# Activation tables loaded ahead of waits, and an expert group's gate product, diagonals and rows moved later, in a two-layer mixer and PEER kernel

## The chip, the cores and the metric

One core of one Trainium2 chip. The metric is the device time of one execution in microseconds (us). TensorE is called PE, VectorE DVE, ScalarE ACT, GpSimd POOL; SP issues the plain loads.

## The reference, cut to what matters

The input is 1024 tokens of 1024 features in fp32. Two layers are run; each is a mixer (an SSD state scan, four heads of stick-breaking attention over all earlier tokens, a short convolution) followed by PEER: every token picks 64 of 16384 experts and adds up their values.

```python
for i in range(DEPTH):                       # 2 layers
    h = rmsnorm(x, norm1_w[i])
    x = x + hybrid_mixer(h, w_in[i], ...)    # projections, convs, SSD scan, attention, w_out
    h = rmsnorm(x, norm2_w[i])
    x = x + peer_ffn(h, peer_w_q[i], peer_sub_keys[i], peer_u[i], peer_v[i])
return rmsnorm(x, final_norm_w)

# peer_ffn, per block of 128 tokens: 4 heads x 16 experts = 64 per token
ue = u[ex]                                                            # gathered rows
act = jax.nn.gelu(jnp.einsum('btd,bthkd->bthk', hx, ue), approximate=False)
out = jnp.einsum('bthk,bthkd->btd', gx * act, v[ex])                  # gx: softmax gate
```

In the attention each head needs sigmoid(-z) and sigmoid(z) of the scores z, a running product along the keys, and then weights times values.

## The kernel before, in words

The tokens are cut into 8 blocks of 128, so the two layers make 16 blocks `n`. Blocks are handled in the nine `GROUPS` [0], [1], [2, 3], [4, 5], ... [14, 15]. Each group has a front and a back. The front is `early(g)` (norm, eleven projection chunks, convolutions) and `mix(g)` (SSD scan, attention heads, output projection, second norm, query projection, keys, top 16, which gives the expert numbers `idx` and the gates `gate`). The back is the 64 expert rows per block, 1024 rows `s` in all, in 256 groups of four rows, `q = s // 4`. The front of group g runs interleaved with the back of group g-1.

The order on each engine is written when the program is built. Every part is a generator that yields a time and then emits its instructions, and `merge` always takes the part with the smallest time. The times of the front are constants such as `F_E1`, `F_N2`, `F_ST2`; row s of the back stands at `step_time(s)`, so "a step" below means one row. Engines wait for each other by semaphores.

One group of four rows goes round like this.

- POOL gathers the four rows (L362), 1 MB each, into four of the ten slots of `ring`; each slot holds an expert's u in its first half and its v in the second.
- DVE takes a dot product per row, `dots<-ring,H` (L662).
- ACT turns four dots into `gel` with Gelu (L885), which needs its own activation table. `tables()` (L680) loads a table when another one stands in the engine.
- DVE's `weights(q)` multiplies `gel` by `gate` into `wgt` (L628), and adds the fourth row's value, times its weight, to `XB` (L635).
- ACT builds three diagonal matrices `diag` from `wgt` (L894). PE's `add_row` uses them to add the other three rows to `acc`, two matmuls a row (L1158). A finished row frees its slot, on which POOL waits for the next gather.

After a block's 64 rows, DVE's `finish` adds `acc` to `XB` (L642), ACT stores the block, and in the second layer `final` (L648) applies the last norm.

In the attention heads PE computes the scores into `pA` (L1052 to L1056), ACT takes the two sigmoids (L806, L807, table SIG), DVE runs the product scan (L526) and the difference (L530), PE turns the weights (L1069), ACT copies them out of `pB` (L818), and PE multiplies by the values (L1081). The heads use the width W of all earlier tokens, up to 1024. Ln, Exp and Square of the norms use the table LOG, Silu uses SIL; Copy is used under any table.

Before, `weights(q)` and ACT's `diag` stand at step 4q+4, PE adds rows 4q and 4q+1 at step 4q+4 and row 4q+2 at 4q+5.

Of the kernel before, what the change touches and what calls it, by code (L numbers as in the profile page):

```python
# [15 lines left out]
NB = SEQ // P  # L16
# [8 lines left out]
TOTAL = ITEMS * SLOTS  # L25
# [77 lines left out]
def build(nc, x, w_all, keys, pk_in, rows_in, norm2, fnorm, norm1, dtw_in, peer, stream, out):  # L103
    with ExitStack() as ctx:
# [262 lines left out]
        def _(dve):  # L367
# [281 lines left out]
                    op1=ALU.mult).then_inc(s_fin, 1)  # L649

            def back():
                for s in range(TOTAL + 8):
                    yield step_time(s)
                    n, k = divmod(s, SLOTS)
                    if s % 4 == 0 and 0 < s <= TOTAL:
                        weights(s // 4 - 1)
                    if s < TOTAL:
                        dve.wait_ge(s_land[s % RING], 16 * (s // RING + 1))
                        if k == 0:
                            dve.wait_ge(s_h2, n + 1)  # L660
                        u = ring[:, s % RING, 0:D]
                        dve.tensor_tensor_reduce(u, u, H[:, n % 3, :], 1.0, 0.0, ALU.mult, ALU.add,  # L662
                                                 dots[:, k:k + 1]).then_inc(s_dot, 1)
                    if k == 3 and n > 0:
                        finish(n - 1)
                    if k == 6 and n > NB:
                        final(n - 1)

            dve.wait_ge(s_pool, 1)
# [3 lines left out]
        def _(act):  # L673
# [3 lines left out]
            def tables(name):  # L677

                if loaded[0] != name:
                    act.preload_act_table_set(name)  # L680
                    loaded[0] = name
# [14 lines left out]
            def early(g):  # L696
# [4 lines left out]
                for i, n in enumerate(seqs):  # L701
                    xs = AR[4 + i]
                    yield base + F_N + 0.012 * i
                    act.wait_ge(s_xe[i], 16 * (g + 1 if i == 0 else g - 1))
                    if i == 0 and g > 0:
                        chunk_used(act, ("w3", g - 1))
                    if n > 0:
                        act.wait_ge(s_hTr, 2 * n)
                    then(act.activation(hTx[:, :, i * P:(i + 1) * P], xs.rearrange("p (c t) -> p c t", c=KT),
                                        ACT.Square, scale=D ** -0.5, accum_out=ss[:, 0:1]))  # L710
                    then(root(ss[:, 1:2], ss[:, 0:1]))
                    act.activation(xs, xs, ACT.Copy, scale=ss[:, 1:2]).then_inc(s_xn, 1)  # L712
# [10 lines left out]
                    evict("x", pre[:, 2 * c:2 * c + 2, 3:3 + T], two((pD, pC)[c % 2]))  # L723
                for c in range(2):
                    yield base + F_E1 + D_E1 * (3 + c + 0.9)
                    act.wait_ge(s_pj, 12 * g + 3 + c + 1)
                    if c == 0 and seqs[0] >= 3:
                        act.wait_ge(s_dot, SLOTS * (seqs[0] - 2))
                    tables(SIL)
                    evict("z", gates(g)[:, 0:nb, c * CC:(c + 1) * CC], tok((pC, pD)[c]), ACT.Silu)  # L730
                yield base + F_E1 + D_E1 * 4.95
                xbcT = conv_out(g)
                act.wait_ge(s_cpre, g + 1)
                tables(SIL)
                for i in range(6):
                    ins = act.activation(xbcT[:, i, 0:T], xbcT[:, i, 0:T], ACT.Silu,
                                         bias=pk[:, L, CB + i:CB + i + 1])
# [10 lines left out]
                    act.wait_ge(s_prod, g)  # L748
                evict("sc", prod[:, :, 2:2 + T], pv)
                yield base + F_E1 + D_E1 * 5.95  # L750
                act.wait_ge(s_sp, g + 1)
                tables(LOG)
                d8 = lambda j: dts[:, j, 0:nb, :]
                then(act.activation(d8(1), d8(0), ACT.Abs))
                then(act.activation(d8(1), d8(1), ACT.Exp, scale=-1.0))
# [16 lines left out]
            def mix(g):  # L772
# [4 lines left out]
                for i, n in enumerate(seqs):  # L777
                    f, u = ssm_times(g)[i]
                    at = base + f
                    yield at + 0.25 * u  # L780
                    act.wait_ge(s_seg, n + 1)
                    tables(LOG)
                    act.activation(dts[:, 5, i, :], dts[:, 4, i, :], ACT.Exp)
                    act.activation(cd[:, :], cd[:, :], ACT.Exp)
                    act.activation(AR[2], AR[2], ACT.Exp).then_inc(s_L, 1)
                    yield at + 0.84 * u
                    act.wait_ge(s_ys, n + 1)
                    then(act.activation(AR[3][:, 0:512], y_ssm, ACT.Square, scale=512 ** -0.5,
                                        accum_out=ss[:, 2:3]))
                    then(root(ss[:, 3:4], ss[:, 2:3]))  # L790
                    act.activation(y_ssm, y_ssm, ACT.Copy, scale=ss[:, 3:4]).then_inc(s_yn, 1)

                def heads():
                    for (n, h, W), (f, d) in zip(head_widths(g), head_times(g)):
                        hb = NH_SB * n + h
                        yield base + f + 0.15 * d
                        act.wait_ge(s_z, hb + 1)
                        if h == 0 and n == seqs[0]:
                            act.wait_ge(s_ynT, last(g) + 1)
                            if g > 0:  # L800
                                act.wait_ge(s_idx, seqs[0])
                                act.wait_ge(s_gate, seqs[0])
                        if h >= 2 or n > seqs[0]:
                            act.wait_ge(s_wTp, hb - 1)
                        tables(SIG)
                        act.activation(AR[h % 2][:, 0:W], pA[:, 0:W], ACT.Sigmoid, scale=-1.0)  # L806
                        act.activation(AR[2 + h % 2][:, 0:W], pA[:, 0:W], ACT.Sigmoid).then_inc(s_sig, 1)  # L807

# [18 lines left out]

                for i, n in enumerate(seqs):
                    yield base + F_N2 + 0.013 * i
                    act.wait_ge(s_x2, 4 * (g + 1))  # L830
                    act.wait_ge(s_pv, NH_SB * (last(g) + 1))
                    if i:
                        act.wait_ge(s_h2, n)
                    then(act.activation(AR[1], XB[:, n % 4, :], ACT.Square, scale=D ** -0.5,
                                        accum_out=ss[:, 4:5]))
                    root(ss[:, 5:6], ss[:, 4:5]).then_inc(s_rs2, 1)
# [16 lines left out]
                                   ACT.Copy).then_inc(s_sc, 1)  # L853
                for i, n in enumerate(seqs):
                    yield base + F_ST2 + D_BLK * i + 0.075
                    act.wait_ge(s_gd, n + 1)
                    tables(LOG)
                    act.activation(gate[:, n % 4, :, :], gate[:, n % 4, :, :], ACT.Exp).then_inc(s_ge, 1)

            def merged(*parts):  # L860
# [13 lines left out]
                    act.dma_start(stream[n * P:(n + 1) * P, :], XB[:, n % 4, :]).then_inc(s_stored[n % 4], 16)  # L874

            def back():
                for s in range(TOTAL + 10):
                    yield step_time(s)
                    n, k = divmod(s, SLOTS)
                    if s % 4 == 3 and s < TOTAL:  # L880
                        act.wait_ge(s_dot, s + 1)
                        if s // 4 >= 16:
                            act.wait_ge(s_wgt, s // 4 - 15)
                        tables(GEL)
                        act.activation(gel[:, k - 3:k + 1], dots[:, k - 3:k + 1], ACT.Gelu).then_inc(s_gel, 1)  # L885
                    if s % 4 == 0 and 0 < s <= TOTAL:
                        q = s // 4 - 1
                        c0 = 4 * q % SLOTS
                        act.wait_ge(s_wgt, q + 1)
                        for j in range(3):  # L890
                            r = 3 * q + j
                            if r >= RD:
                                act.wait_ge(s_vused, r - RD + 1)
                            act.activation(diag[:, r % RD, :], ident[:, :], ACT.Copy,  # L894
                                           scale=wgt[:, c0 + j:c0 + j + 1]).then_inc(s_diag, 1)
                    if k == 4 and 0 < n <= NB:
                        store(n - 1)
                    if k == 4 and n > NB:
                        act.wait_ge(s_xo, n)
                        then(act.activation(H[:, (n - 1) % 3, :], XB[:, (n - 1) % 4, :], ACT.Square,  # L900
                                            scale=D ** -0.5, accum_out=smP[:, 0:1]))
                        root(smP[:, 1:2], smP[:, 0:1]).then_inc(s_fr, 1)
                    if k == 8 and n > NB:
                        store(n - 1)

            act.wait_ge(s_pool, 1)
# [3 lines left out]
        def _(pe):  # L910
# [250 lines left out]
                mm.then_inc(s_vused, 1)  # L1161

            def back():
                for s in range(4, TOTAL + 2):
                    yield step_time(s)
                    q = s // 4 - 1
                    if s % 4 == 0:
                        add_row(4 * q)
                        add_row(4 * q + 1)
                    if s % 4 == 1:  # L1170
                        add_row(4 * q + 2)

            pe.wait_ge(s_pool, 1)
# [43 lines left out]
```

## Time and profile before

| | before |
|---|---|
| median of 3 runs | 3991.53 us (3991.04 to 4002.32) |
| the profiled execution's own time | 3993.68 us |
| its span | 3991.9 us |
| PE busy | 3147.1 us (79%) |
| DVE busy | 2547.5 us (64%) |
| ACT busy | 1058.8 us (27%) |
| POOL busy | 1147.5 us (29%) |
| mean granted clock of PE | 0.881 of full |
| DMA | 1282.43 MB, mean 321 GB/s |

No engine is busy throughout: the shares are means over stages with different limits. [...]

### The profile page before, as it was taken

How to read it: one execution, taken by the hardware profiler on the slowest of the kernel's cores; microseconds unless marked ns; L12 is line 12 of the kernel's file. 1: busy time of each engine (PE TensorE's matmuls, PEld its weight loads, DVE VectorE, ACT ScalarE, POOL GpSimd, SP SyncE). 2: the span in 40 equal slices, each digit the busy share in tenths (PEclk: the TensorE clock that was granted, in tenths of full speed). 3: DMA queues.
4: the chain of work that ended last, by engine and by line, in shares of the span. 5: the costliest groups of instructions: out<-in, count | busy, mean ns of one | idle time of the engine just before them, and what ended most of it. 6: DMA issues, size and time to landing. Idle time of an engine off the chain costs nothing. (4 is left out here: it accounts for less than half of the span.)

```text
span 3991.9 us, 33876 instructions
## 1 busy us (share of the span) xinstructions
PE 3147.1 (79%) x11216; PEld 1973.4 (49%) x11216; DVE 2547.5 (64%) x5477; ACT 1058.8 (27%) x2117; POOL 1147.5 (29%) x1039
## 2 busy tenths in 40 slices
PE   7586888678785988959787797878878598895766
PEld 6454555455363654636454463545536365462222
DVE  2565454676658766586657766577665876659665
ACT  2131222222422224212322233213242223422111
POOL 0131111123332233222333233332323233233443
PEclk9788888889897998979888898988989799897888
DMA  5597766498897987979998898979979798797998
GB/s 224 223 379 283 284 240 250 166 368 342 317 357 298 356 341 270 347 291 372 358 342 325 331 351 330 361 292 364 350 290 358 289 366 343 263 351 304 407 421 349
DMA packets 181036, 1282.43 MB, mean 321 GB/s; under 512 B 21120, under 2 KB 21376, under 8 KB 27904
## 3 DMA queue, kind: packets, MB, share of 16 engines
q0 software_dynamic: 147456, 1073.81, 69.5%
q1 hardware_dynamic: 31104, 198.07, 12.5%
q10 hardware_dynamic: 2304, 8.39, 0.5%
q8 instruction: 92, 1.51, 0.1%
q14 instruction: 80, 0.66, 0.0%
HBM read 1271.80 MB, written 8.39 MB: 321 GB/s over the span
## 5 line engine op out<-in xcount | busy, mean ns | idle before, releaser
L1158 PE MATMUL acc<-ring,diag 128*128 128x512 f32 x3072 | 1633.0, 681 | 573.2 <-ACT diag L894 509.8
L362 POOL DMA_INDIRECT ring<-in_peer,idx x1024 | 1145.1, 1118 | 2814.4 <-PE acc L1158 2427.3
L662 DVE CUSTOM_DVE_ANT_0 ring<-ring,H 128x1024 f32<-128x1024 f32 x1024 | 1227.3, 1220 | 191.9 <-DMA ring<-in_peer,idx 184.9
L1158 PEld LDWEIGHTS acc<-ring,diag 128*128 128x128 f32 x3072 | 651.1, 220 | 1359.5 <-issue 759.0
L680 ACT ACT_TABLE_LOAD x296 | 379.8, 1283 | 748.3 <-DVE dots L662 542.5
L934 PE MATMUL pD<-hTx,wst 128*128 128x256 f32 (+1 forms) x1536 | 350.1, 386 | 30.7 <-ACT kT L715 20.9
L934 PEld LDWEIGHTS pD<-hTx,wst 128*128 128x128 f32 x1536 | 293.6, 203 | 98.3 <-ACT kT L715 28.2
L635 DVE SCALAR_TENSOR_TENSOR XB<-ring,wgt,XB 128x1024 f32<-128x1024 f32 x256 | 328.9, 1285 | 10.1 <-DVE wgt L628 1.2
L885 ACT ACTIVATE gel<-dots 128x4 f32<-128x4 f32 x256 | 52.4, 205 | 964.6 <-DVE dots L662 963.1
L894 ACT ACTIVATE diag<-ident,wgt 128x128 f32<-128x128 f32 x768 | 251.8, 392 | 154.9 <-DVE wgt L628 154.9
L628 DVE TENSOR_TENSOR wgt<-gel,gate 128x4 f32<-128x4 f32 x256 | 41.5, 162 | 296.3 <-ACT gel L885 294.5
L526 DVE TENSOR_TENSOR_SCAN ar<-ar 128x128 f32<-128x128 f32 (+7 forms) x64 | 86.9, 1357 | 212.4 <-ACT ar L807 212.4
L1123 PE MATMUL pA<-hTx,wst 128*128 128x256 f32 (+1 forms) x1024 | 218.4, 371 | 4.2 <-ACT hTx L841 2.2
L1123 PEld LDWEIGHTS pA<-hTx,wst 128*128 128x128 f32 x1024 | 186.6, 194 | 38.8 <-issue 14.6
L1100 PE MATMUL pA<-wst,yT 128*128 128x256 f32 x720 | 167.0, 382 | 3.3 <-DMA wst<-in_w_all 2.3
L540 DVE TENSOR_TENSOR XB<-XB,pA 128x512 f32<-128x512 f32 (+1 forms) x36 | 22.6, 628 | 213.0 <-PE pA L1100 213.0
L1100 PEld LDWEIGHTS pA<-wst,yT 128*128 128x128 f32 x720 | 137.7, 192 | 35.0 <-issue 16.0
L934 PE MATMUL pC<-hTx,wst 128*128 128x256 f32 (+1 forms) x512 | 109.1, 366 | 0.3 <-DMA wst<-in_w_all 0.3
L941 PE MATMUL pD<-wst,hTx 128*128 128x256 f32 x480 | 107.3, 379 | 0.0
L927 PE MATMUL pD<-ident,ar 128*128 128x128 f32 x64 | 14.2, 363 | 116.6 <-ACT ar L712 116.6
L934 PEld LDWEIGHTS pC<-hTx,wst 128*128 128x128 f32 x512 | 92.7, 190 | 22.6 <-issue 12.1
L941 PEld LDWEIGHTS pD<-wst,hTx 128*128 128x128 f32 x480 | 91.0, 190 | 21.0 <-issue 7.8
(187 smaller groups left out, 2689.5 us busy)
## 6 DMA issues: line engine op xcount, KB each, us to landing
wst<-in_w_all SPq DMA_DIRECT2D x152, 1024.0 KB, 9.0
ring<-in_w_all SPq DMA_DIRECT2D x19, 1024.0 KB, 14.9
ring<-in_peer,idx POOLq DMA_INDIRECT x1024, 8.6
ar<-in_x SPq DMA_DIRECT2D x8, 512.0 KB, 3.5
XB<-in_x SPq DMA_DIRECT2D x8, 512.0 KB, 8.3
stream<-XB ACTq DMA_DIRECT2D x8, 512.0 KB, 4.1
ar<-stream SPq DMA_DIRECT2D x8, 512.0 KB, 3.7
XB<-stream SPq DMA_DIRECT2D x8, 512.0 KB, 8.7
```

The lines of the kernel that those rows point to most:

```text
L362: pool.indirect_dma_start(ring[:, s % RING, :], None, peer[:, :], bass.IndirectOffsetOnAxis(idx[:, n % 4, k:k + 1], 0)).then_inc(s_land[s ...
L526: then(dve.tensor_tensor_scan(tb[:, W - 1::-1] if W == D else tb[:, 0:W][:, ::-1], tb[:, W - 1::-1] if W == D else tb[:, 0:W][:, ::-1], tb ...
L635: stt(out=xo, in0=ring[:, s % RING, D:2 * D], scalar=wgt[:, k + DS:k + DS + 1], in1=xo, op0=ALU.mult, op1=ALU.add).then_inc(s_vdve, 1)
L662: dve.tensor_tensor_reduce(u, u, H[:, n % 3, :], 1.0, 0.0, ALU.mult, ALU.add, dots[:, k:k + 1]).then_inc(s_dot, 1)
L680: act.preload_act_table_set(name)
L885: act.activation(gel[:, k - 3:k + 1], dots[:, k - 3:k + 1], ACT.Gelu).then_inc(s_gel, 1)
L894: act.activation(diag[:, r % RD, :], ident[:, :], ACT.Copy, scale=wgt[:, c0 + j:c0 + j + 1]).then_inc(s_diag, 1)
L934: mm = pe.matmul(bank[:, j * T:(j + 1) * T], w[:, k, j * P:(j + 1) * P], hTx[:, k, 0:T], start=(k == 0), stop=(k == KT - 1))
L941: mm = pe.matmul(bank[:, i * CC:(i + 1) * CC], hTx[:, k, i * P:(i + 1) * P], w[:, k, :], start=(k == 0), stop=(k == KT - 1))
L1100: mm = pe.matmul(pA[:, 512 * (c % 2) + i * CC:512 * (c % 2) + (i + 1) * CC], src, w[:, k, :], start=(k == 0), stop=(k == KT - 1))
L1123: mm = pe.matmul(pA[:, 512 * (c % 2) + f * T:512 * (c % 2) + (f + 1) * T], w[:, k, f * P:(f + 1) * P], hTx[:, k, 0:T], start=(k == 0), sto ...
L1158: mm = pe.matmul(acc[:, j * 512:(j + 1) * 512], diag[:, r % RD, :], ring[:, s % RING, D + j * 512:D + (j + 1) * 512], start=(k == 0), stop ...
```

## The change

It has three parts. First, on ACT each `tables(...)` call is written ahead of the semaphore waits of the activation it serves instead of behind them. Second, on DVE `weights(q)` is written behind the dot of row 4q+4 instead of ahead of it. Third, ACT's `diag` moves from step 4q+4 to 4q+5, PE's rows from 4q+4 and 4q+5 to 4q+5 and 4q+6, and `finish`, `final` and the stores one or two steps with them. Nothing is computed differently.

```diff
 # DVE
             def back():
-                for s in range(TOTAL + 8):
+                for s in range(TOTAL + 12):
                     yield step_time(s)
                     n, k = divmod(s, SLOTS)
-                    if s % 4 == 0 and 0 < s <= TOTAL:
-                        weights(s // 4 - 1)
                     if s < TOTAL:
                         dve.wait_ge(s_land[s % RING], 16 * (s // RING + 1))
...
                         dve.tensor_tensor_reduce(u, u, H[:, n % 3, :], 1.0, 0.0, ALU.mult, ALU.add,
                                                  dots[:, k:k + 1]).then_inc(s_dot, 1)
-                    if k == 3 and n > 0:
+                    if s % 4 == 0 and 0 < s <= TOTAL:
+                        weights(s // 4 - 1)
+                    if k == 4 and n > 0:
                         finish(n - 1)
-                    if k == 6 and n > NB:
+                    if k == 8 and n > NB:
                         final(n - 1)
 # ACT: first norm of a group; the same is done for z, conv, softplus, segment sums, y norm and gates
                     yield base + F_N + 0.012 * i
+                    tables(LOG)
                     act.wait_ge(s_xe[i], 16 * (g + 1 if i == 0 else g - 1))
...
 # ACT: heads
                         yield base + f + 0.15 * d
+                        tables(SIG)
                         act.wait_ge(s_z, hb + 1)
...
                             act.wait_ge(s_wTp, hb - 1)
-                        tables(SIG)
                         act.activation(AR[h % 2][:, 0:W], pA[:, 0:W], ACT.Sigmoid, scale=-1.0)
...
 # ACT: second norm
                     yield base + F_N2 + 0.013 * i
+                    tables(LOG)
                     act.wait_ge(s_x2, 4 * (g + 1))
...
 # ACT: back
                     if s % 4 == 3 and s < TOTAL:
+                        tables(GEL)
                         act.wait_ge(s_dot, s + 1)
                         if s // 4 >= 16:
                             act.wait_ge(s_wgt, s // 4 - 15)
-                        tables(GEL)
                         act.activation(gel[:, k - 3:k + 1], dots[:, k - 3:k + 1], ACT.Gelu).then_inc(s_gel, 1)
-                    if s % 4 == 0 and 0 < s <= TOTAL:
+                    if s % 4 == 1 and 1 < s <= TOTAL + 1:
                         q = s // 4 - 1
...
-                    if k == 4 and 0 < n <= NB:
+                    if k == 6 and 0 < n <= NB:
                         store(n - 1)
...
 # PE
             def back():
-                for s in range(4, TOTAL + 2):
+                for s in range(4, TOTAL + 3):
                     yield step_time(s)
                     q = s // 4 - 1
-                    if s % 4 == 0:
+                    if s % 4 == 1:
                         add_row(4 * q)
                         add_row(4 * q + 1)
-                    if s % 4 == 1:
+                    if s % 4 == 2:
                         add_row(4 * q + 2)
```

Behind the edits the changed kernel's lines count a little differently: its L660 is L662 of before, its L808 and L888 are L806 and L885, its L897 and L1161 are L894 and L1158, its L1055 to L1072 are L1052 to L1069.

**ACT in the heads.** The rows are those of the first two heads of block 14 (W = 896): `pA` are the scores, `pB` the turned weights. Before:

```order
L680 ACT_TABLE_LOAD [waits s_idx,s_gate,s_ynT,s_z]
L806 ACTIVATE ar<-pA 128x896
L807 ACTIVATE ar<-pA 128x896
L680 ACT_TABLE_LOAD [waits s_wgt,s_dot]
L885 ACTIVATE gel<-dots 128x4
L894 ACTIVATE diag<-ident,wgt 128x128 [waits s_vused,s_wgt]
L894 ACTIVATE diag<-ident,wgt 128x128 [waits s_vused] x2
L818 ACTIVATE ar<-pB 128x896 [waits s_ynT,s_wTp]
L680 ACT_TABLE_LOAD [waits s_z]
```

The same place in the changed kernel:

```order
L680 ACT_TABLE_LOAD
L808 ACTIVATE ar<-pA 128x896 [waits s_idx,s_gate,s_ynT,s_z]
L809 ACTIVATE ar<-pA 128x896
L680 ACT_TABLE_LOAD
L888 ACTIVATE gel<-dots 128x4 [waits s_wgt,s_dot]
L897 ACTIVATE diag<-ident,wgt 128x128 [waits s_vused,s_wgt]
L897 ACTIVATE diag<-ident,wgt 128x128 [waits s_vused] x2
L820 ACTIVATE ar<-pB 128x896 [waits s_ynT,s_wTp]
L680 ACT_TABLE_LOAD
```

The sequence is the same here; the waits have moved from the loads to the activations behind them.

**PE in the heads.** These are three expert rows, the turn of a head's weights and the scores of the next head, in the same stretch. Before:

```order
L1158 MATMUL acc<-ring,diag 128x512 [waits s_land0,s_diag]
L1158 MATMUL acc<-ring,diag 128x512
L1158 MATMUL acc<-ring,diag 128x512 [waits s_land1,s_diag]
L1158 MATMUL acc<-ring,diag 128x512
L1158 MATMUL acc<-ring,diag 128x512 [waits s_land2,s_diag]
L1158 MATMUL acc<-ring,diag 128x512
L1069 MATMUL pB<-ident,ar 128x128 [waits s_ys,s_w]
L1069 MATMUL pB<-ident,ar 128x128 x6
L1052 MATMUL pA<-kT,qT 128x512 [waits s_sig]
L1052 MATMUL pA<-kT,qT 128x256
```

Of the change:

```order
L1161 MATMUL acc<-ring,diag 128x512 [waits s_land0,s_diag]
L1161 MATMUL acc<-ring,diag 128x512
L1161 MATMUL acc<-ring,diag 128x512 [waits s_land1,s_diag]
L1161 MATMUL acc<-ring,diag 128x512
L1072 MATMUL pB<-ident,ar 128x128 [waits s_ys,s_w]
L1072 MATMUL pB<-ident,ar 128x128 x6
L1055 MATMUL pA<-kT,qT 128x512 [waits s_sig]
L1055 MATMUL pA<-kT,qT 128x256
L1058 MATMUL pA<-maskn,ident 128x128
L1059 MATMUL pA<-kT,qT 128x128
L1161 MATMUL acc<-ring,diag 128x512 [waits s_land2,s_diag]
L1161 MATMUL acc<-ring,diag 128x512
```

The group's third row now stands behind the next head's scores.

**DVE where a pair of blocks ends.** This is the last row group of block 7 (q = 127) and the first row of block 8, whose gather can only be issued once the new `idx` is there. Before:

```order
L602 TENSOR_TENSOR gate<-gate,gsum 128x64 [waits s_dve]
L628 TENSOR_TENSOR wgt<-gel,gate 128x4 [waits s_gel]
L635 SCALAR_TENSOR_TENSOR XB<-ring,wgt,XB 128x1024 [waits s_vdve,s_land1,s_wgt]
L662 ISA ring,dots<-ring,H 128x1024 [waits s_h2,s_land2]
L662 ISA dots 128x1
```

Of the change:

```order
L602 TENSOR_TENSOR gate<-gate,gsum 128x64 [waits s_dve]
L660 ISA ring,dots<-ring,H 128x1024 [waits s_h2,s_land2]
L660 ISA dots 128x1
L628 TENSOR_TENSOR wgt<-gel,gate 128x4 [waits s_gel]
L635 SCALAR_TENSOR_TENSOR XB<-ring,wgt,XB 128x1024 [waits s_vdve,s_land1,s_wgt]
```

The old group's gate product now stands behind a dot that waits for the new block's first row (`s_land2`).

## Rows read from the trace of the kernel before

**Rows 1.** The waits of the whole span: engine, line, releaser: us, times, longest us.
```profile
POOL ring L362 <- PE acc L1158: 2427.3, 647, 23.1
...
PE acc L1158 <- ACT diag L894: 509.8, 135, 18.0
```
**Rows 2.** PE's wait for diagonals in the stretches 0:790, 790:3700 and 3700:3992.
```profile
PE acc L1158 <- ACT diag L894: 81.3, 17, 18.0
...
PE acc L1158 <- ACT diag L894: 345.1, 91, 10.0
...
PE acc L1158 <- ACT diag L894: 83.4, 27, 5.5
```
**Rows 3.** Windows: length, busy of PE, PEld, DVE, ACT, POOL, granted clock, DMA share.
```profile
2250.00:2345.00 95.00, 92.33 (x378) 66.75 (x377) 66.74 (x136) 28.07 (x58) 28.73 (x27) 1.00 0.94 368
...
2420.00:2522.00 102.00, 77.26 (x230) 37.63 (x229) 63.10 (x97) 44.62 (x79) 36.49 (x32) 0.87 0.89 338
...
2636.00:2682.00 46.00, 22.68 (x38) 8.92 (x36) 44.08 (x124) 7.03 (x18) 12.43 (x11) 0.74 0.66 248
3700.00:3990.00 290.00, 194.38 (x347) 77.03 (x345) 180.73 (x285) 40.41 (x123) 124.94 (x108) 0.84 0.96 397
```
**Rows 4.** ACT's waits over the whole span.
```profile
ACT gel L885 <- DVE dots L662: 963.1, 101, 25.9
ACT L680 <- DVE dots L662: 542.5, 95, 20.5
...
ACT L680 <- PE pA L1056: 126.3, 34, 10.1
```
**Rows 5.** ACT's timeline in the heads of blocks 14 and 15.
```profile
3373.51 0.92 ACT L806 ACTIVATE ar<-pA 128x896 f32<-128x896 f32 x1
...
3389.32 1.28 ACT L680 ACT_TABLE_LOAD   x1 [1.39 <-PE pA L1056]
3390.61 0.92 ACT L806 ACTIVATE ar<-pA 128x896 f32<-128x896 f32 x1
...
3425.34 0.92 ACT L806 ACTIVATE ar<-pA 128x896 f32<-128x896 f32 x1
...
3438.79 1.02 ACT L806 ACTIVATE ar<-pA 128x1024 f32<-128x1024 f32 x1
```
**Rows 6.** DVE's timeline between the sigmoids and rows of one such head.
```profile
3375.26 2.02 DVE L526 TENSOR_TENSOR_SCAN ar<-ar 128x896 f32<-128x896 f32 x1 [2.96 <-ACT ar L807]
...
3378.33 0.15 DVE L628 TENSOR_TENSOR wgt<-gel,gate 128x4 f32<-128x4 f32 x1
...
3379.72 1.22 DVE L662 CUSTOM_DVE_ANT_0 ring<-ring,H 128x1024 f32<-128x1024 f32 x1
```
**Rows 7.** PE's timeline at the start of the same stretch.
```profile
3362.48 5.23 PE L1158 MATMUL acc<-ring,diag 128*128 128x512 f32 x8 [5.85 <-ACT diag L894]
3367.55 0.60 PE L1038 MATMUL pC<-ident,ar 128*128 128x128 f32 x4
...
3378.97 7.24 PE L1158 MATMUL acc<-ring,diag 128*128 128x512 f32 x12 [6.78 <-ACT diag L894]
```
**Rows 8.** ACT's timeline at the second norm of a pair.
```profile
2565.26 1.28 ACT L680 ACT_TABLE_LOAD   x1
```
**Rows 9.** ACT's timeline in the first 10 us.
```profile
4.37 1.28 ACT L709 ACT_TABLE_LOAD   x1 [4.37 <-DMA ar<-in_x]
...
6.83 1.28 ACT L680 ACT_TABLE_LOAD   x1
```
**Rows 10.** DVE's timeline where block 8's rows begin.
```profile
2214.53 0.16 DVE L628 TENSOR_TENSOR wgt<-gel,gate 128x4 f32<-128x4 f32 x1 [0.95 <-ACT gel L885]
...
2222.44 1.23 DVE L662 CUSTOM_DVE_ANT_0 ring<-ring,H 128x1024 f32<-128x1024 f32 x1 [6.43 <-DMA ring<-in_peer,idx]
```
**Rows 11.** DVE's waits over the whole span, and its timeline in the last stage.
```profile
DVE wgt L628 <- ACT gel L885: 294.5, 185, 10.5
...
3877.72 0.16 DVE L628 TENSOR_TENSOR wgt<-gel,gate 128x4 f32<-128x4 f32 x1 [0.27 <-ACT gel L885]
```

More of the change, by code:

```diff
@@ L725, in early @@
                     yield base + F_E1 + D_E1 * (3 + c + 0.9)
+                    tables(SIL)
                     act.wait_ge(s_pj, 12 * g + 3 + c + 1)
@@ L728, in early @@
                         act.wait_ge(s_dot, SLOTS * (seqs[0] - 2))
-                    tables(SIL)
                     evict("z", gates(g)[:, 0:nb, c * CC:(c + 1) * CC], tok((pC, pD)[c]), ACT.Silu)
@@ L732, in early @@
                 xbcT = conv_out(g)
+                tables(SIL)
                 act.wait_ge(s_cpre, g + 1)
-                tables(SIL)
                 for i in range(6):
@@ L750, in early @@
                 yield base + F_E1 + D_E1 * 5.95
+                tables(LOG)
                 act.wait_ge(s_sp, g + 1)
-                tables(LOG)
                 d8 = lambda j: dts[:, j, 0:nb, :]
@@ L780, in mix @@
                     yield at + 0.25 * u
+                    tables(LOG)
                     act.wait_ge(s_seg, n + 1)
-                    tables(LOG)
                     act.activation(dts[:, 5, i, :], dts[:, 4, i, :], ACT.Exp)
@@ L786, in mix @@
                     yield at + 0.84 * u
+                    tables(LOG)
                     act.wait_ge(s_ys, n + 1)
@@ L829, in mix @@
                     yield base + F_N2 + 0.013 * i
+                    tables(LOG)
                     act.wait_ge(s_x2, 4 * (g + 1))
@@ L855, in mix @@
                     yield base + F_ST2 + D_BLK * i + 0.075
+                    tables(LOG)
                     act.wait_ge(s_gd, n + 1)
-                    tables(LOG)
                     act.activation(gate[:, n % 4, :, :], gate[:, n % 4, :, :], ACT.Exp).then_inc(s_ge, 1)
@@ L876, in back @@
             def back():
-                for s in range(TOTAL + 10):
+                for s in range(TOTAL + 14):
                     yield step_time(s)
@@ L895, in back @@
                                            scale=wgt[:, c0 + j:c0 + j + 1]).then_inc(s_diag, 1)
-                    if k == 4 and 0 < n <= NB:
+                    if k == 6 and 0 < n <= NB:
                         store(n - 1)
-                    if k == 4 and n > NB:
+                    if k == 6 and n > NB:
                         act.wait_ge(s_xo, n)
@@ L902, in back @@
                         root(smP[:, 1:2], smP[:, 0:1]).then_inc(s_fr, 1)
-                    if k == 8 and n > NB:
+                    if k == 10 and n > NB:
                         store(n - 1)
```

## The prediction

> **What bounds the kernel now.** I read the table of waits first. POOL waits 2427 us for a ring slot that PE frees, and PE in turn waits 510 us, 135 times, for ACT's diagonals [rows 1]. Those are the two ends of one loop: gather, four dots, Gelu, gate product, diagonals, rows, free slots. The reader is to see there that PE is the engine whose idle time could come back, and that this idle time is ended by a chain of small operations on DVE and ACT.
>
> Next I cut that wait by stretch. 81 us lie before 790 us, 345 us in the seven pairs of blocks, and 83 us behind 3700 us [rows 2]. The windows say which of these can be won. From 2250 to 2345 us (projections) PE is busy 92 of 95 us at a granted clock of 1.00: no wait to remove. From 2420 to 2522 (attention heads) PE is busy 77 of 102 us, DVE 63, ACT 45: nobody is full, the stretch is a chain of latencies. From 2636 to 2682 (top 16) DVE is busy 44 of 46 us. Behind 3700 us the DMA share is 0.96 at 397 GB/s: there the transfers set the pace, and PE's waits cost nothing [rows 3]. So the gain must come from the heads and from the few serial places of the front.
>
> Last come ACT's waits. In 95 places a table load, not the Gelu behind it, is what waits for the dots, and in 34 places it is what waits for a head's scores [rows 4]. There the load begins only when the data has come.
>
> **The change, part by part.** All terms are differences of the profiled execution, whose own time is 3993.7 us, 2.2 us above the median of the three runs.
>
> *Loads ahead of waits.* A load takes 1.28 us [rows 5]. Hoisted, it runs inside the wait, if ACT is idle for at least that long before the data comes. The lower bound of a hoist is nothing (ACT was not idle, or the chain is not on the path), the upper 1.28 us each. At the start two loads stand in series with the first norm [rows 9]: one automatic, behind the arrival of x, one before the Ln. Both go in front of the arrival: -2.6. At the second norm the load lies between Square and Ln [rows 8] with all of the query projection behind it; nine groups at 1.28 give -11.5. The first norm of a group has the same form at eight boundaries, 10 us at most. Since the old group's last diagonals come near it, I take -6.
>
> The Trainium skill, page "ScalarE: Activation LUTs", section "What ACT_TABLE_LOAD costs", prices a switch at about 1283 ns for the load and about 1380 ns for a drain, 2.66 us together. In this trace the load at 3389.32 begins the sigmoid at 3390.61, 1.29 us later [rows 5], which holds no drain of that size between load and activation. With the page's figure the two terms of start and second norm would be about twice as large, some 29 us for 14; the row decides, and the sum keeps 1.28.
>
> *The heads.* There are 64 of them, four a block. In the order of before, 20 have this form on ACT: sigmoid, load, Gelu, diagonals, copy of the turned weights, load, next sigmoid. In such a head the three rows, which need the diagonals, stand on PE ahead of the turn and of the next scores, so the head takes 17.1 us (from 3373.51 to 3390.61). In the form where the diagonals come behind the next sigmoid it takes 13.45 us (from 3425.34 to 3438.79) [rows 5]. In the changed order 11 of the 20 keep the first form, 9 go to forms with the copy or the sigmoid ahead of the diagonals.
>
> - Of the 11: the load ahead of the sigmoid goes into the wait for the scores, -1.28. The third row moves behind the next scores: twelve half rows took 7.24 us [rows 7], a third of that is -2.41. The gate product now has one more dot ahead of it: scan and difference already run to 3378.33, and a dot takes 1.22 [rows 6], so +1.22. Together -2.47, times 11: -27.
> - Of the 9: at most 17.10 - 13.45 = 3.65 us each, at least nothing, since narrower heads have less to hide. I take 3, nearer to the measured pair: -27.
> - Of the other 44 heads, 14 have a waiting sigmoid load (34 less 20): -18 at most, -5 if each also pays the +0.93 derived below. I take -11.
>
> The head term is -65. In each pair the transposes of the y block (L1038) also stood behind two rows that themselves waited 5.85 us [rows 7]; they move in front of those two. That starts DVE's dots up to 5 us earlier but not the scores behind the same rows; of 0 to 5 per pair I take 1: -7.
>
> *The gate product one dot later, outside the heads.* DVE waited 185 times, 294.5 us, 1.59 us in the mean, for the Gelu [rows 11]. With the load ahead of the wait, the Gelu is done inside the added dot. For a group whose load waited, the product then stands 1.22 us behind the last dot where it stood some 1.6: -0.35. For a group with the table already loaded it stood 0.27 us behind the dots [rows 11], so it comes 0.93 us later or so. By the 95 of 256 groups with a waiting load the mean is 0.63 x 0.93 - 0.37 x 0.35 = +0.46. Of the 108 waits of PE outside the tail about half lie outside the heads, so +25 is one bound. The other is the third row behind front matmuls, 2.41 us for some 25 groups: -60. In the projections and the output projections PE is full, which covers both. I take -10, near the middle. If the cover is not there, the +25 stands.
>
> *DMA, SP, POOL.* The stores move two rows later and only the last one is near the end; transfers are as many as before. In the last stage a slot comes free some 2.4 us later, against a queue of gathers that is always full there [rows 3]: nothing.
>
> Sum: -2.6 - 11.5 - 6 - 65 - 7 - 10 = -102. From 3993.7 that gives 3891.6, and beside the median some 3889; I say 3890 us.
>
> **Rivals.**
>
> *The two halves cancel (same).* The sequence of the heads may matter less than I think, if PE's rows are bound by the gate product alone. Then the hoists give 2.6 + 11.5 + 34 x 1.28 = 58 us, and the later product costs 0.46 us at 108 waits, 50 us: about -8, 3983 us. For it: in the heads DVE's scan, not the Gelu, is what holds the product back [rows 6], so the added dot is paid in full. Against it: one third of the rows leaves the chain.
>
> *A product behind a landing (slower).* Where a pair ends, the last gate product of the old block stood at 2214.53, and the next dot could start only at 2222.44, when the new block's first row had landed [rows 10]. Behind that dot the product comes at 2223.7, 9.1 us later, with three rows and four slots behind it. Eight such boundaries are 73 us; with the +50 of the first rival and its gain of 58 the time is 3994 + 73 + 50 - 58, some 4060 us. It decides once the new block's gathers reach the old group's four slots before those are freed: six other slots lie in between, or if the next norm's matmuls queue behind those rows on PE. In the order the matmuls of the norm come ahead, and PE waits there anyway, so I take it as hidden.
>
> The Trainium skill, page "Perfetto Trace Analysis", section "Tensor Engine Instruction (MATMUL, LD_WEIGHTS)", says that ACT and DVE are strict FIFO, and only PE's queue reorders a little, for weight loads. By that rule the product cannot pass the waiting dot, which is this rival. The trace agrees in so far as DVE stood idle 6.43 us ahead of that dot [rows 10].
>
> *More than the sum.* If the heads turn to the 13.45 us form at large, half of the 345 us of the pairs [rows 2] comes back, 172, and with the start, the norms and the boundaries (20) the time is about 3800 us. Against it: 11 heads keep the slow form, and the rows that remain have to run.
>
> **How the numbers follow.** About 0.3%, 12 us, is what a measurement of this kernel can tell from no change. My forecast, 3820 to 3945, gets 0.60: heads from -30 to -110, the rest from -18 to -60. Cancelling gets 0.18, half of it faster than 12 us and half within; the slower rival 0.10; the larger gain 0.12. So faster is 0.60 + 0.12 + 0.09 = 0.81, same 0.09, slower 0.10. The range goes from 3790 to 3988: it holds the forecast, nearly all of the cancelling case and part of the larger gain, and leaves the slower one out.
>
> **What the changed profile would show.** If right: ACT's table loads wait for almost nothing, and the Gelu and sigmoids carry those waits instead; heads of block 14 take about 14.5 us for 17; PE's wait for diagonals is some 80 to 100 us smaller in the pairs and unchanged in the tail; DVE's wait for the Gelu is nearly gone. At the boundary the old block's product comes 9 us later and PE's next projections no later. Wrong: if PE's wait for diagonals stays at 345 us in the pairs though the load waits are gone, the product's extra dot has taken it back; if the gathers at a boundary wait for the old group's slots, the landing did. A head time of 17 us would say that the third row was not in the chain.

## The result and the profile after

The changed kernel takes 3768.22 us (median of 4 runs, 3759.84 to 3774.93) against 3992.48 us for the kernel before; the ratio is 0.9432, with a 95% interval from 0.9407 to 0.9457. That is 224 us or 5.7% less. The forecast was 3890 us, the right way but less than half of the gain; the measured time lies 22 us below the low end of its range and nearest to the case "more than the sum" (3800 us).

The waits of the changed kernel, over the whole span of 3768.4 us (engine, line, releaser: us, times, longest), beside [rows 1], [rows 4] and [rows 11]:

```profile
POOL ring L362 <- PE acc L1161: 2144.3, 609, 20.9
ACT gel L888 <- DVE dots L660: 1290.4, 186, 25.7
...
PE acc L1161 <- ACT diag L897: 384.2, 118, 14.5
...
DVE ring L660 <- DMA ring<-in_peer,idx: 312.7, 196, 10.2
ACT diag L897 <- DVE wgt L628: 312.6, 142, 8.9
```

and the costliest group lines of the page (busy, mean ns of one, idle before):

```profile
L1161 PE MATMUL acc<-ring,diag 128*128 128x512 f32 x3072 | 1562.4, 658 | 420.7 <-ACT diag L897 384.2
...
L680 ACT ACT_TABLE_LOAD x296 | 379.8, 1283 | 13.2 <-POOL maskn L350 3.2
```

The loads are as many and as long as before, but all of them together wait 13.2 us where two releasers alone accounted for 542.5 and 126.3 us [rows 4]; the Gelu now carries that wait. DVE's wait for the Gelu fell from 294.5 us [rows 11] to 56.5, and ACT's wait for the product rose from 154.9 to 312.6. PE waits 126 us less for diagonals. The same line, cut at 747 and 3474 us, where the stages of [rows 2] begin and end here:

```profile
PE acc L1161 <- ACT diag L897: 73.9, 19, 14.5
...
PE acc L1161 <- ACT diag L897: 227.2, 71, 10.0
...
PE acc L1161 <- ACT diag L897: 83.0, 28, 5.8
```

In the pairs 345.1 became 227.2 us, 118 less; the last stage kept its 83 us and costs the same. ACT's timeline over the heads of block 14, beside [rows 5], shows that the heads are not of one length any more:

```profile
3171.40 0.92 ACT L808 ACTIVATE ar<-pA 128x896 f32<-128x896 f32 x1 [8.98 <-PE pA L1059]
...
3186.08 1.28 ACT L680 ACT_TABLE_LOAD   x1
3187.47 0.92 ACT L808 ACTIVATE ar<-pA 128x896 f32<-128x896 f32 x1
...
3200.18 0.92 ACT L808 ACTIVATE ar<-pA 128x896 f32<-128x896 f32 x1 [3.42 <-PE pA L1059]
...
3209.82 0.92 ACT L808 ACTIVATE ar<-pA 128x896 f32<-128x896 f32 x1
...
3222.27 1.02 ACT L808 ACTIVATE ar<-pA 128x1024 f32<-128x1024 f32 x1 [0.31 <-PE pA L1059]
```

From sigmoid to sigmoid they take 16.1, 12.7, 9.6 and 12.5 us, 12.7 in the mean; before they took 17.1, 17.0, 17.7 and 13.45 [rows 5 show the first and the fourth], 16.3 in the mean.

To see where the time came from I cut each trace at the starts of `idx` (L597) and of the sigmoids of each group's first and last head. "Block 1" is the stretch between the `idx` of blocks 0 and 1, the last stage begins with the `idx` of block 14. The first line gives lengths, the others differences to it, in us. The three middle columns are summed over the groups [2, 3] to [14, 15]; "idx to first head" begins with the `idx` of the first block of the group before.

```
kernel             start  block 1  idx to first head  heads  last head to idx  last stage
before            145.5    265.6             1480.0  611.6            1140.8       348.4
the change         -2.6    -12.3              -56.9 -114.5             -37.2         0.0
hoists alone       -4.1     -7.6              -13.1  -56.8             -13.9         1.1
PE's rows alone     1.6    -17.5              -57.9  -75.2             -43.9         1.0
third row alone     1.0    -12.7               -5.3  -28.7              -7.0         2.5
hoists + product   -4.9      7.7               31.4  -26.8              -5.9         0.1
hoists + steps     -4.3    -16.4              -48.1 -127.0             -40.3         0.9
hoists + two steps -4.3    -11.7                4.9 -125.8             -42.6         1.9
hoists + spread    -5.2    -19.3              -73.7 -148.6             -69.9         0.4
```

Of the 223.5 us of the two spans, 114.5 lie in the heads, but 94 lie between the heads, where the sum of the forecast had some 34 (second norms 11.5, boundaries 6, transposes 7, rows and product 10).

### The profile page after: what moved, and what is told of

The parts are those of the page before. It is cut to its first block, busy times and chain, and to the rows that moved or that the text cites. A ratio compares the mean times of both kernels' runs of the same rounds, so it can differ in the third digit from the quotient of the medians.

```text
span 3768.4 us, 33881 instructions
## 1 busy us (share of the span) xinstructions
PE 3079.2 (82%) x11216; PEld 1944.1 (52%) x11216; DVE 2541.8 (67%) x5477; ACT 1058.6 (28%) x2116; POOL 1223.4 (32%) x1039
## 4 chain that ended last, share of the span: by engine, by line
PE 60%; DVE 16%; DMA 11%; issue 6%; ACT 6%; POOL 1%; ACTq 0%; DVEq 0%; POOLq 0%
PE acc L1161 26%; DMA ring<-in_peer,idx 10%; PE pD L937 8%; PE pA L1126 6%; PE pA L1103 6%; DVE ring L660 4%; PE pC L937 3%; PE pD L944 3%; ACT L680 2%; PE pC L944 1%; DVE ar L611 1%; PE pB L1139 1%; PE pA L1055 1%; DVE ar L526 1%; ACT ar L809 1%
## 5 line engine op out<-in xcount | busy, mean ns | idle before, releaser
L362 POOL DMA_INDIRECT ring<-in_peer,idx x1024 | 1221.0, 1192 | 2518.7 <-PE acc L1161 2144.3
L1161 PE MATMUL acc<-ring,diag 128*128 128x512 f32 x3072 | 1562.4, 658 | 420.7 <-ACT diag L897 384.2
L660 DVE CUSTOM_DVE_ANT_0 ring<-ring,H 128x1024 f32<-128x1024 f32 x1024 | 1232.0, 1222 | 321.8 <-DMA ring<-in_peer,idx 312.7
L1161 PEld LDWEIGHTS acc<-ring,diag 128*128 128x128 f32 x3072 | 629.2, 211 | 1170.1 <-issue 675.3
L888 ACT ACTIVATE gel<-dots 128x4 f32<-128x4 f32 x256 | 52.5, 205 | 1291.5 <-DVE dots L660 1290.4
L680 ACT ACT_TABLE_LOAD x296 | 379.8, 1283 | 13.2 <-POOL maskn L350 3.2
L937 PEld LDWEIGHTS pD<-hTx,wst 128*128 128x128 f32 x1536 | 294.9, 203 | 102.6 <-issue 26.5
L897 ACT ACTIVATE diag<-ident,wgt 128x128 f32<-128x128 f32 x768 | 251.2, 392 | 312.9 <-DVE wgt L628 312.6
L820 ACT ACTIVATE ar<-pB 128x128 f32<-128x128 f32 (+7 forms) x64 | 41.4, 646 | 175.0 <-PE pB L1072 175.0
```

Of the source, the lines that this page charges most:

```text
L362: pool.indirect_dma_start(ring[:, s % RING, :], None, peer[:, :], bass.IndirectOffsetOnAxis(idx[:, n % 4, k:k + 1], 0)).then_inc(s_land[s ...
L897: act.activation(diag[:, r % RD, :], ident[:, :], ACT.Copy, scale=wgt[:, c0 + j:c0 + j + 1]).then_inc(s_diag, 1)
L937: mm = pe.matmul(bank[:, j * T:(j + 1) * T], w[:, k, j * P:(j + 1) * P], hTx[:, k, 0:T], start=(k == 0), stop=(k == KT - 1))
L1161: mm = pe.matmul(acc[:, j * 512:(j + 1) * 512], diag[:, r % RD, :], ring[:, s % RING, D + j * 512:D + (j + 1) * 512], start=(k == 0), stop ...
```

## The experiments

All gains below are (1 - ratio) of 3992 us, where the ratio is of runs on one chip. The step edits are named for what moves: *product* (DVE's `weights(q)` behind the next dot), *diagonals* (ACT) and *rows* (PE). Where the diagonals move, `finish`, `final` and the stores move with them.

The two theories, set up after the result: the hoists do nearly all of it (148 waiting loads at 1.28 us are 190 us), or the steps do, since rows that wait for diagonals no longer stand ahead of the front's work.

**Hoists alone.** Every `tables(...)` ahead of its waits; nothing else.

```diff
                     if s % 4 == 3 and s < TOTAL:
+                        tables(GEL)
                         act.wait_ge(s_dot, s + 1)
...
-                        tables(GEL)
```

> Only the loads stand ahead of their waits; products, diagonals and rows stay where they were. Hoist theory (148 waiting loads at 1.28 us are 190 us, and nearly all lie on the chain): 3800 to 3830 us. Step theory (the gain comes from rows that no longer stand ahead of the front's work): 3900 to 3940 us, that is half of the 190 us or less. The sum of the forecast for this part alone (start, norms, sigmoids of the heads): 3930 us.

Measured 3898.68 us, ratio 0.9758 (0.9742 to 0.9774): 97 us, half of 190 and just below the span that the step theory gave. The loads are a part, not the whole.

**The steps without hoists.** Product, diagonals and rows moved, with `finish`, `final` and the stores.

```diff
-                    if s % 4 == 0 and 0 < s <= TOTAL:
-                        weights(s // 4 - 1)
                     if s < TOTAL:
...
+                    if s % 4 == 0 and 0 < s <= TOTAL:
+                        weights(s // 4 - 1)
```

> Only the product behind the next dot and the diagonals and rows a step later; the loads wait as before. Step theory: 3850 to 3890 us, about half of the gain of 224 us or more. Hoist theory: 3970 to 4040 us, nothing or a loss from the later product.

Measured 3852.91 us, 0.9647 (0.9631 to 0.9663): 141 us. With the hoists' 97 that makes 238 for the 227 of the whole: two nearly independent gains, and the hoist theory alone falls.

**Hoists and steps, product ahead of the dot as before.**

> Loads ahead of waits, diagonals and rows a step later, but the product ahead of the next dot as before. If the later product is a cost that the rest outweighs, this is faster than the whole change: 3740 to 3760 us. If DVE's dot ahead of the product is itself a gain (DVE does not stand and wait for the Gelu): 3790 to 3830 us. If the product's place is indifferent: 3768 us.

```diff
 # against the change: DVE
+                    if s % 4 == 0 and 0 < s <= TOTAL:
+                        weights(s // 4 - 1)
                     if s < TOTAL:
```

Measured 3755.17 us, 0.9394 (0.9378 to 0.9410), 242 us. The interval of the whole change begins at 0.9407, so the two all but part, though they were timed in two sets of runs: the later product is no gain here and costs some 15 us. By the table that cost lies in the heads (-114.5 for -127.0), not at the boundaries behind `idx` (-56.9 for -48.1).

**Hoists and product, rows at their old steps.**

> Loads ahead of waits and the product behind the next dot, but diagonals and rows at their old steps. Step theory: the rows now stand ahead of front work and come later by a dot, 3910 to 3960 us. Hoist theory: 3770 to 3830 us, the steps give little.

```diff
 # against the change: ACT, and PE alike
-                    if s % 4 == 1 and 1 < s <= TOTAL + 1:
+                    if s % 4 == 0 and 0 < s <= TOTAL:
                         q = s // 4 - 1
```

Measured 3995.2 us, 0.9998 (0.9988 to 1.0009), outside what either theory gave. This is the forecast's rival "the two halves cancel", in a kernel that keeps the old steps: the product eats the whole 97 us of the hoists. Its waits show how, ACT's first and PE's below:

```profile
ACT diag L897 <- DVE wgt L628: 437.8, 192, 11.8
```

```profile
PE acc L1161 <- ACT diag L897: 582.0, 135, 19.2
```

With hoists alone these were 170.0 and 463.3 us. The diagonals wait 268 us longer for the product, PE 119 us longer for the diagonals. By the table, the product costs 44.5 us between `idx` and the first head (31.4 for the hoists' -13.1), 30.0 us in the heads and 15.3 us in block 1.

**Steps alone: diagonals and rows.**

> Only the diagonals, rows, finish and stores a step later; loads wait as before, the product stands ahead of the next dot. If the steps act by themselves and the later product costs some 14 us as it does beside the hoists: 3830 to 3845 us. If the steps need the product's move to gain: 3880 us or more.

```diff
-                    if s % 4 == 0 and 0 < s <= TOTAL:
+                    if s % 4 == 1 and 1 < s <= TOTAL + 1:
                         q = s // 4 - 1
...
-                    if s % 4 == 0:
+                    if s % 4 == 1:
                         add_row(4 * q)
```

Measured 3845.07 us, 0.9630 (0.9614 to 0.9647): 148 us. Beside the hoists' 97 that is 245, for the 242 of both together.

**PE's rows alone a step later.**

> Only PE's rows stand a step later; ACT builds the diagonals where it did. Theory that PE's order is the cause (turns and scores of the front no longer stand behind rows that wait): 3840 to 3880 us. Theory that ACT's order is the cause (copies and sigmoids no longer stand behind diagonals that wait): 3950 to 3985 us.

```diff
-                    if s % 4 == 0:
+                    if s % 4 == 1:
                         add_row(4 * q)
                         add_row(4 * q + 1)
-                    if s % 4 == 1:
+                    if s % 4 == 2:
                         add_row(4 * q + 2)
```

Measured 3808.76 us, 0.9545 (0.9529 to 0.9561): 182 us, the largest single gain, below the span I gave it and more than with the diagonals moved too. So PE's order alone gives this gain, and moving ACT's diagonals, with `finish`, `final` and the stores, takes 34 us of it back; which of these does is not shown. PE's wait for diagonals in this kernel:

```profile
PE acc L1158 <- ACT diag L894: 312.7, 86, 14.6
```

That is 197 us and 49 waits fewer than in [rows 1], and 48 us less than with the diagonals moved as well (361.0). Diagonals alone a step later was not tried: PE's rows could then wait for diagonals that stand, on ACT, behind work waiting for results of PE's own later matmuls.

**The third row alone a step later.**

> Only the third row of a group stands a step later on PE (from the step behind the other two to the second one behind). The forecast's term of 2.41 us in some heads: 3940 to 3970 us. If it is the first two rows, which wait for the diagonals, that hold the front up: 3980 to 3995 us.

```diff
-                    if s % 4 == 1:
+                    if s % 4 == 2:
                         add_row(4 * q + 2)
```

Measured 3948.66 us, 0.9897 (0.9880 to 0.9913): 41 us. In its profiled execution the heads are 28.7 us shorter, where the forecast had 11 times 2.41, or 26.5. The forecast's mechanism exists, near its forecast size, but it is less than a quarter of what PE's order gives; the rest comes only when the first two rows move as well.

**Two steps later, with hoists.** Diagonals at 4q+6, rows at 4q+6 and 4q+7, product ahead of the dot.

> Loads ahead of waits, product ahead of the next dot, diagonals and rows two steps later than before. If there are still rows that wait ahead of front work: 3680 to 3735 us. If one step was enough, later freed slots take it back: 3760 to 3800 us. Theory that slots bound it: above 3800 us.

```diff
-                    if s % 4 == 0:
+                    if s % 4 == 2:
                         add_row(4 * q)
...
-                    if s % 4 == 1:
+                    if s % 4 == 3:
                         add_row(4 * q + 2)
```

Measured 3812.15 us, 0.9559 (0.9525 to 0.9592): 66 us behind one step. The table of stages puts the loss between `idx` and the first head (4.9 for -48.1 with one step); the heads are as fast. The expectation's theory of slots fits both the time and the trace. At six of the seven boundaries one of the first ten gathers of the new block waits 19.1 to 20.4 us for a slot that the old block's rows still hold; with one step (hoists and steps) the longest such wait is 2.4 to 2.8 us. One of them, on POOL:

```profile
2133.74 0.94 POOL L362 DMA_INDIRECT ring<-in_peer,idx  x1 [19.10 <-PE acc L1161]
```

How much of the 66 us this wait accounts for was not measured.

**Hoists and PE's rows.** Diagonals and product stay, and with them `finish`, `final` and the stores.

> Loads ahead of waits and PE's rows a step later; product and diagonals where they were before. If both gains stand beside each other (hoists 95 us, PE's rows 181 us): 3700 to 3735 us, the fastest of all. If earlier diagonals only help while loads still wait: 3750 to 3770 us, as with the diagonals a step later.

```diff
+                        tables(GEL)
                         act.wait_ge(s_dot, s + 1)
...
-                    if s % 4 == 0:
+                    if s % 4 == 1:
                         add_row(4 * q)
```

Measured 3735.86 us, 0.9361 (0.9345 to 0.9378): 255 us, 24 short of the two gains added up, and 28 better than the change.

**Hoists and rows one a step.** Rows at 4q+5, 4q+6, 4q+7; the rest as in the last one.

> As the kernel with hoists and PE's rows a step later, but the three rows stand one a step, at 4q+5, 4q+6 and 4q+7. If the second row ahead of the front still costs something: 3670 to 3715 us. If slots that come free later take it back: 3735 to 3800 us.

```diff
                     if s % 4 == 1:
                         add_row(4 * q)
+                    if s % 4 == 2:
                         add_row(4 * q + 1)
-                    if s % 4 == 2:
+                    if s % 4 == 3:
                         add_row(4 * q + 2)
```

Measured 3684.05 us, 0.9235 (0.9216 to 0.9254): 305 us, the fastest of all, and 78 us more than the change by the ratios. PE's wait and its timeline in the heads of block 14:

```profile
PE acc L1161 <- ACT diag L897: 256.2, 73, 14.6
```

```profile
3104.77 1.74 PE L1084 MATMUL pC<-ar,vc 128*64 128x128 f32 x14
3106.44 1.98 PE L1161 MATMUL acc<-ring,diag 128*128 128x512 f32 x4
3108.26 0.93 PE L1072 MATMUL pB<-ident,ar 128*128 128x128 f32 x7
3109.03 1.88 PE L1161 MATMUL acc<-ring,diag 128*128 128x512 f32 x4
3110.84 1.55 PE L1055 MATMUL pA<-kT,qT 64*128 64x512 f32 x4
```

Single rows (x4) fill the gaps between values, turns and scores, and no row on these lines waits; the row at 3096.22, before them, waited 3.64 us.

**Loads by kind.** Only the sigmoids' loads hoisted, and only the Gelu's:

> Only the sigmoids' loads in the heads stand ahead of their waits. Forecast: 34 waiting loads on the chain, 44 us at most, 3948 to 3965 us. If the rows behind ACT's diagonals hold the heads, nothing: 3985 to 3995 us.

```diff
+                        tables(SIG)
                         act.wait_ge(s_z, hb + 1)
...
-                        tables(SIG)
```

> Only the Gelu's loads stand ahead of their waits; 95 of them wait in the kernel before. If about half of them lie on the chain, 3925 to 3945 us; if the Gelu's load is nearly all of the 95 us of the hoists, 3895 to 3910 us; the forecast gave it a share in 10 us: 3975 to 3990 us.

```diff
+                        tables(GEL)
                         act.wait_ge(s_dot, s + 1)
...
-                        tables(GEL)
```

Measured 3950.53 us, 0.9900 (0.9882 to 0.9917), and 3946.49 us, 0.9894 (0.9873 to 0.9914): 40 and 42 us. The rest of the hoists' 97 is 15 us, known only to some 12 us, as each of the three gains has an interval of 6 to 8 us either way. The 34 waiting sigmoid loads take 44 us, so nearly all of that was on the chain; of the 95 waiting Gelu loads (122 us) about a third was.

## Why the prediction was wrong, step by step

**What bounds the kernel: right.** The gain sits where PE waits, in the heads and between them; the last stage, which the transfers pace, changed by less than 0.1 us. The start changed by -2.6 for a forecast of -2.6, but that this fits so well is luck: the stretch also holds block 0's second norm, for which the forecast had another 1.28, and the two kernels of the table without hoists differ there from before by 1.0 and 1.6 us.

**The loads: the prices hold, but the Gelu's term is missing.** The sigmoid loads gave 40 us for a bound of 44. Start, second norm and boundaries were to give 20; what the hoists gave beside sigmoid and Gelu is 15, give or take 12. The Gelu's loads gave 42 us by themselves; I had netted them against the later product, at -0.35 a group, and so did not see them as a term. With the steps moved the hoists are still worth 86 us (227 less 141). The Trainium skill's price of a switch, 2.66 us with a drain (page "ScalarE: Activation LUTs", section "What ACT_TABLE_LOAD costs"), is not what these rows show: the load at 3186.08 has its sigmoid at 3187.47, 1.39 us later. The copy ahead of it ran until 3186.07, so no drain stands in front of the load either.

**The later product: right as a price for one group, wrong in its sum.** ACT's 268 us more of waiting for the product, over 256 groups, are 1.05 us a group, between the +0.93 and the +1.22. With the rows at their old steps it costs 97 us, twice my bound of 50, and the "cancel" rival is what that kernel does. With the rows a step later it costs some 15 us: the price depends on where the rows stand, and the forecast took it for a constant.

**The rows: this step failed.** The working of the heads let only the third row leave the chain, "a third of that is -2.41", in 11 heads, and outside the heads I took "-10, near the middle" of +25 and -60. I saw in the order that the third row passed the scores and priced that; the rows 4q and 4q+1 had moved a step as well, and on PE they had been the ones that waited for diagonals with the front's matmuls behind them. The third row alone gives 41 us, all three 182. (The twelve "half rows" of 7.24 us are the twelve records of three rows, four a row, so the third of them is one row, as priced.) In the change the heads gave 114.5 us for the forecast's 65, and the stretches between them 94 for some 34. By the figure for the hoists alone, 3930 us, some 62 us of the forecast's 102 were loads; that leaves 40 us for product, diagonals and rows together, which gave 141 by themselves.

The pair of head forms was misread too. I put the head of 13.45 us [rows 5] down to diagonals that come behind the next sigmoid. In the trace ACT builds them at 3433.61, ahead of that sigmoid at 3438.79. What sets this head apart from the first is PE's order: no row starts between its sigmoid at 3425.34 and the end of the next scores.

```profile
3430.30 1.66 PE L1069 MATMUL pB<-ident,ar 128*128 128x128 f32 x7 [2.70 <-DVE ar L530]
3431.89 3.35 PE L1052 MATMUL pA<-kT,qT 64*128 64x512 f32 x4
...
3436.62 5.71 PE L1158 MATMUL acc<-ring,diag 128*128 128x512 f32 x8
```

So the trace of before already held a head in which all rows stood behind the scores. The rival "more than the sum" is nearest in its time, but not in its working: of the 172 us that it takes from the pairs' wait for diagonals, 118 went.

Between the heads the largest part, 56.9 us, lies from `idx` to the next first head, where the new block's first rows meet the next norm and its projections. After `idx` in the kernel before, PE ran rows first and the projections behind them:

```profile
2210.49 0.20 DVE L597 TENSOR_SCALAR idx<-eid 128x64 uint32<-128x64 f32 x1
```

```profile
2244.01 6.37 PE L1158 MATMUL acc<-ring,diag 128*128 128x512 f32 x8 [6.89 <-issue]
2250.21 3.62 PE L934 MATMUL pD<-hTx,wst 128*128 128x256 f32 x16
```

In the changed kernel, at the same boundary, DVE's and PE's timelines read:

```profile
2077.50 0.19 DVE L597 TENSOR_SCALAR idx<-eid 128x64 uint32<-128x64 f32 x1
...
2089.38 1.22 DVE L660 CUSTOM_DVE_ANT_0 ring<-ring,H 128x1024 f32<-128x1024 f32 x1 [8.80 <-DMA ring<-in_peer,idx]
...
2090.53 0.16 DVE L628 TENSOR_TENSOR wgt<-gel,gate 128x4 f32<-128x4 f32 x1
```

```profile
2104.59 5.46 PE L937 MATMUL pD<-hTx,wst 128*128 128x256 f32 x16 [0.78 <-DVE hTx L387]
2112.68 2.84 PE L1161 MATMUL acc<-ring,diag 128*128 128x512 f32 x6 [2.63 <-DVE XB L642]
```

The projections start 27.1 us behind `idx` where they started 39.7 us behind it: they now run ahead of the new block's rows. It is the same at the other boundaries, and PE's rows alone do it: at the six from block 2 to block 12 the projections start 38.4 to 40.2 us behind `idx` before, 26.6 to 27.9 with the change, and 26.6 to 28.1 with PE's rows alone a step later. Not all of the 12.6 us stay: over seven groups the stretch is 56.9 us shorter, 8.1 a group.

**The slower rival: its wait came, its price only with the rows at their old steps.** The old block's product stands 13.0 us behind `idx` for 4.0 before [rows 10], 9 us later as worked out, behind a dot that waits for a landing. The gathers do wait for the old group's slots, which the forecast had named as a sign of being wrong: of the new block's first ten, one waits 9.22 us for PE's rows, where none waited more than 1.22 us for a slot before. The projections do not wait for it, and the stretch behind `idx` is no longer than with the product ahead of the dot (-56.9 for -48.1). With the rows at their old steps the later product does cost there, 44.5 us of the 73 that the rival gave. The rule of the Trainium skill (page "Perfetto Trace Analysis", section "Tensor Engine Instruction (MATMUL, LD_WEIGHTS)") that DVE keeps strict order agrees with the 8.80 us of idle time in front of that dot: the Gelu that the product needs had ended at 2080.21.

**What is left open.** Why moving the diagonals on ACT, with `finish`, `final` and the stores, costs 34 us beside PE's rows was not taken apart further, nor how much of the second step's loss is the wait for slots. The spread of rows was measured only with the hoists, and with diagonals and product unmoved.

## What to carry to other kernels

On an engine that works in order, look for the instruction that waits and count everything that stands behind it, not only what it does itself: moving a waiting row behind ready work gave 182 us, the hoisted loads 97. When several instructions move, price each of them at each place; the ones that waited matter more than the one whose new place catches the eye. A result that is produced earlier than its reader needs it did no harm here: the kernels that moved PE's rows and left the diagonals were the faster ones, so try the reader's place first.

## What the runs showed of the hardware

What a PE row costs depends on the clock that it is granted, and I had priced all rows alike. In the changed kernel's heads of block 14, two rows (x8, four records a row) took 6.33 us after 6.65 us of idle time, and 3.70 us where PE had waited 0.72 us:

```profile
3178.01 6.33 PE L1161 MATMUL acc<-ring,diag 128*128 128x512 f32 x8 [6.65 <-ACT diag L897]
...
3194.12 3.70 PE L1161 MATMUL acc<-ring,diag 128*128 128x512 f32 x8 [0.72 <-ACT diag L897]
```

The windows of these two stretches (columns as in [rows 3]) give a granted clock of 0.57 for the first and 1.00 for the second:

```profile
3178.00:3184.20 6.20, 6.19 (x9) 2.56 (x10) 4.28 (x7) 0.55 (x2) 1.01 (x1) 0.57 0.66 238
3194.10:3197.80 3.70, 3.67 (x9) 1.48 (x9) 3.14 (x5) 2.64 (x4) 1.42 (x1) 1.00 0.99 394
```

In the first 4 us of the first stretch it was 0.50, the lower of the two levels (1.2 GHz); 1.00 is the upper (2.4 GHz).

Over the whole execution the mean granted clock rose from 0.881 of full to 0.904, and PE's busy time fell from 3147.1 to 3079.2 us with the same 11216 matmuls. So up to 68 of the 224 us are the same work done at a higher clock, for which the forecast had no term; how much of it lies on the path was not measured.
